# Two FFN1 panels moved ahead of two ada pieces, their first four k chunks multiplied in fp32

**Profiler page.** One profiled execution on the slowest core, in us unless ns is written; L12 is line 12 of the kernel. 1 busy time (PEld: TensorE's weight loads), 2 busy tenths in 40 slices (PEclk: granted clock), 3 DMA queues, 4 the chain that ended last, 5 costly groups with the idle time before them and its releaser, 6 DMA issues.

```text
span 393.7 us, 4508 instructions; the slowest of 8 cores (390.7 to 393.7 us)
## 1 busy us (share of the span) xinstructions
PE 356.7 (91%) x1652; PEld 283.2 (72%) x1652; DVE 320.8 (81%) x503; ACT 200.1 (51%) x311; POOL 7.5 (2%) x16
## 2 busy tenths in 40 slices
PE   3256999999999999999999999999899899989992
PEld 1225478888888888888888887875587777768881
DVE  0557884794849987978899999979899699989897
ACT  2114374444343634443624547398388677657630
POOL 0000000000000000000000020000000000000011
PEclk9996999999999999999999999999999999999997
DMA  7999999999999999998999999998999999989931
GB/s 195 322 330 342 296 344 335 313 312 306 326 330 346 330 326 337 326 335 295 320 308 299 338 333 305 323 308 280 346 320 325 354 333 334 353 251 319 336 108 65
DMA packets 14343, 121.10 MB, mean 308 GB/s; under 512 B 1457, under 2 KB 2481, under 8 KB 6258
## 3 DMA queue, kind: packets, MB, share of 16 engines
q1 hardware_dynamic: 13634, 118.33, 91.1%
q0 software_dynamic: 688, 2.49, 2.3%
HBM read 120.29 MB, written 0.52 MB: 307 GB/s over the span
## 4 chain that ended last, share of the span: by engine, by line
PE 62%; DVE 18%; DMA 14%; ACT 3%; issue 2%; SPq 1%; POOL 1%; DVEq 0%; ACTq 0%
PE ps L453 12%; PE ps L455 12%; PE ps L454 12%; DMA w_raw<-down 9%; PE ps L494 7%; PE ps L495 6%; PE ps L496 6%; DMA piece<-ada 5%; DVE piece L965 5%; DVE low L346 4%; DVE w_lo L943 2%; PE ps L479 1%; PE ps L629 1%; DVE u_lo L1021 1%; DVE stats L1041 1%
## 5 line engine op out<-in xcount | busy, mean ns | idle before, releaser
L453 PE MATMUL ps<-high,u_hi 128*128 128x512 f32 (+1 forms) x296 | 119.1, 402 | 9.5 <-DVE low L346 7.6
L346 DVE TENSOR_TENSOR low<-raw,high 128x1024 fp32r<-128x1024 f32 (+1 forms) x100 | 115.4, 1198 | 9.2 <-ACT high L735 9.0
L455 PE MATMUL ps<-high,u_lo 128*128 128x512 f32 (+1 forms) x296 | 115.5, 390 | 0.0
L454 PE MATMUL ps<-low,u_hi 128*128 128x512 f32 (+1 forms) x296 | 115.3, 390 | 0.0
L735 ACT ACTIVATE high<-raw 128x1024 fp32r<-128x1024 f32 (+1 forms) x100 | 97.8, 1040 | 4.0 <-DMA raw<-up 3.9
L965 DVE SCALAR_TENSOR_TENSOR piece<-piece,c_row 128x1024 f32<-128x1024 f32 x72 | 84.8, 1220 | 15.8 <-DMA piece<-ada 15.7
L453 PEld LDWEIGHTS ps<-high,u_hi 128*128 128x128 f32 x296 | 56.0, 189 | 23.9 <-DVE low L346 8.8
L455 PEld LDWEIGHTS ps<-high,u_lo 128*128 128x128 f32 x296 | 56.0, 189 | 11.8
L454 PEld LDWEIGHTS ps<-low,u_hi 128*128 128x128 f32 x296 | 56.2, 190 | 10.3
L943 DVE TENSOR_TENSOR w_lo<-w_raw,w_hi 128x1024 fp32r<-128x1024 f32 x40 | 47.1, 1221 | 17.8 <-ACT w_hi L745 17.7
L494 PE MATMUL ps<-w_hi,gt_hi 128*128 128x512 f32 (+1 forms) x154 | 56.3, 366 | 5.0 <-DVE gt_lo L952 5.0
(11 more groups left out here) (120 smaller groups left out, 242.5 us busy)
## 6 DMA issues: line engine op xcount, KB each, us to landing
raw<-up SPq DMA_DIRECT2D x22, 2048.0 KB, 17.7
piece<-ada SPq DMA_DIRECT2D x17, 2048.0 KB, 15.9
w_raw<-down SPq DMA_DIRECT2D x20, 1024.0 KB, 11.5
raw<-w_in SPq DMA_DIRECT2D x2, 2048.0 KB, 17.5
raw<-w_out SPq DMA_DIRECT2D x2, 2048.0 KB, 14.9
piece<-ada SPq DMA_DIRECT2D x4, 512.0 KB, 32.0
piece<-down SPq DMA_DIRECT2D x2, 1024.0 KB, 11.1
h<-x_rows SPq DMA_DIRECT2D x2, 512.0 KB, 12.2
```

Source lines behind the costliest of these rows:

```text
L346: eng.tensor_tensor(low[s][:, k, 0:n], raw[s][:, k, 0:n], high[w % HIGH][:, k, 0:n].bitcast(f32), ALU.subtract).then_inc(low_ok, 1)
L453: pe.matmul(out, x_h, high[hs][:, k, 0:n], start=(k == 0), stop=False)
L454: pe.matmul(out, x_h, low[ls][:, k, 0:n], start=False, stop=False)
L455: mm = pe.matmul(out, x_l, high[hs][:, k, 0:n], start=False, stop=(k == last))
```

**Old kernel.**

- time, median of 3 (lowest, highest): 416.62 us (396.44, 424.53)
- time of the profiled execution: 395.5 us
- its span, slowest core: 393.7 us
- busy: TensorE, VectorE, ScalarE: 356.7 (91%), 320.8 (81%), 200.1 us (51%)
- moved by DMA: 121.10 MB, mean 308 GB/s
- chain of waits: TensorE, VectorE, DMA, ScalarE: 62%, 18%, 14%, 3% of the span
- of it DMA w_raw<-down, DMA piece<-ada: 9%, 5%
- one ada product on VectorE (L965): 1220 ns mean, 72 of them
- high part, low part of 128 x 1024 (L735, L346): 1040 ns, 1198 ns mean
- busy tenths of TensorE in the first slices of 9.8 us: 3 2 5 6 9 9 9

**Reference program.**

```python
mods = c_act @ w_ada + b_ada                 # c_act = silu(c); 9 units of 1024: shift, scale, gate x 3
(sh1, sc1, gt1, sh2, sc2, gt2, sh3, sc3, gt3) = jnp.split(mods, 9, axis=-1)

u = h * (1 + sc1) + sh1
f = (silu(u @ ffn1_w1) * (u @ ffn1_w3)) @ ffn1_w2          # D = 1024, D_FF = 2816
h = layer_norm(ALPHA * h + 0.5 * (1 + gt1) * f, ln1_g, ln1_b)

u = h * (1 + sc2) + sh2                                    # mixing: attention with sinks and a window
z = u @ w_in + b_in                                        # of 128, beside a multi-scale pooling
y = concat([attention(z), pooling(z)]) @ w_out + b_out
h = layer_norm(ALPHA * h + (1 + gt2) * y, ln2_g, ln2_b)

u = h * (1 + sc3) + sh3                                    # second SwiGLU, as the first
f = (silu(u @ ffn2_w1) * (u @ ffn2_w3)) @ ffn2_w2
h = layer_norm(ALPHA * h + 0.5 * (1 + gt3) * f, ln3_g, ln3_b)
```

**Modification.** The load order becomes ada 0, ada 1, panel 0, panel 1, ada 2, ada 3. Four more ada pieces (4, 5, 10 and 11) stand one or two places ahead of where they stood. Piece 3 comes as one transfer, where it came in four. The matmuls of k chunks 0 to 3 of panels 0 and 1 read the raw panel and the fp32 input (`first_u`), one fp32 matmul each; only chunks 4 to 7 of them are split into high and low. Both panels then go on chunk by chunk together, and the last piece's groups are taken in the order 0, 2, 1, 3, so that chunk 6 has its scale and shift before chunk 7. The matmuls that kept TensorE busy between the quarters (`stay_busy`) fall away except the first four.

```diff
 
 
 LOADS = (
-    "d0 w2 d1 w3 a4 d2 w4 w5 d3 a5 w6 d4 a6 a7 d5 a8 a9 d6 w7 w8 d7 w9 a10 d8 w10 a11 d9 a12 "
+    "d0 w2 d1 a4 w3 d2 w4 a5 w5 d3 w6 d4 a6 a7 d5 a8 a9 d6 w7 w8 d7 a10 w9 d8 a11 w10 d9 a12 "
     "a13 d10 z0 z1 z2 o0 a14 o1 a15 g0 g1 g2 g3 d11 g4 d12 g5 g6 d13 a16 d14 g7 d15 g8 d16 g9 d17 d18 "
     "g10 d19 l0 m0 a17"
 )
...
 
 def stream():
 
-    order = [("ada", 0), ("ada", 1), ("w", 0), ("ada", 2), ("ada", 3), ("w", 1)]
+    order = [("ada", 0), ("ada", 1), ("w", 0), ("w", 1), ("ada", 2), ("ada", 3)]
     for load in LOADS.split():
         kind, base = KINDS[load[0]]
         order.append((kind, base + int(load[1:])))
...
 ORDER = stream()
 STREAM = [what for what in ORDER if what[0] not in ("w2", "second")]
 PLACE = {what: n for n, what in enumerate(STREAM)}
-QUARTERED = (PLACE["ada", EARLY - 1],)
+PAIRS = (0, 2, 1, 3)
+WHOLE = 4
 
 
 
...
 
         def tick(w, q):
 
-            return 4 * w + q + 1
+            return 4 * w + q + 1 - 2 * min(w + 1, FIRST)
 
 
         halves, parts = (slice(0, H), slice(H, D)), (slice(0, H), slice(H, H + 2 * P), slice(H + 2 * P, D))
         last_parts = slice(0, 2 * P), slice(2 * P, H), slice(H, D)
         PARTS = [list(zip(cols, banks)) for cols, banks in ((halves, (0, 1)), (halves, (2, 3)), (parts, (4, 5, 1)), (last_parts, (2, 3, 0)))]
         PARTS_BEFORE = [sum(len(p) for p in PARTS[:l]) for l in range(5)]
+
+        def first_u(k):
+
+            return (tmp if k < WHOLE else gate)[:, k % 4 * 2 * P:(k % 4 + 1) * 2 * P]
 
         def part_of(cols, bank):
             return ps[:, bank, 0:cols.stop - cols.start]
...
                     dst = dst[:, :, 0:width(x)]
                 else:
                     src = t["up"][1, x - G0]
-                if n in QUARTERED:
-                    for q in range(GROUPS):
-                        rows = src.shape[1] // GROUPS
-                        part = slice(q * rows, (q + 1) * rows)
-                        sp.dma_start(dst[:, part], src[:, part]).then_inc(raw_in[SLOT[n]][q], 16)
-                else:
-                    sp.dma_start(dst[:, :, :], src).then_inc(raw_in[SLOT[n]][0], 16)
+                sp.dma_start(dst[:, :, :], src).then_inc(raw_in[SLOT[n]], 16)
 
             def load_last(j):
 
...
 
             pe.wait_ge(c_ok, 1)
             stay_busy(TR + 1, 4)
-            for q in range(EARLY):
-                for tile in range(2):
-                    mm = panel_product(bank(tile), 0, tile, 2 * q, 2 * q + 2, U1, per=1, first=tile == PREV)
-                    if q == EARLY - 1:
-                        mm.then_inc(up_done, 1)
-                stay_busy(TR + 1, (0, 4, 2, 0)[q])
+
+            for w in range(FIRST):
+                n = PLACE["w", w]
+                landed(pe, n)
+                for k in range(WHOLE):
+                    pe.wait_ge(u32_ok, k + 1)
+                    for tile in range(2):
+                        pe.matmul(bank(2 * w + tile), first_u(k)[:, tile * P:(tile + 1) * P], raw[SLOT[n]][:, k], start=(k == 0), stop=False)
+            for k in range(WHOLE, KC):
+                for w in range(FIRST):
+                    for tile in range(2):
+                        mm = panel_product(bank(2 * w + tile), w, tile, k, k + 1, U1, per=1, first=tile == PREV)
+                        if k == KC - 1:
+                            mm.then_inc(up_done, 1)
             for tile in range(2):
-                panel_product(bank(2 + tile), 1, tile, 0, KC, first=tile == PREV).then_inc(up_done, 1)
                 gated_transposes(tile)
             down(0)
             gated_transposes(2)
...
             load_table(ACT.Silu)
             act.wait_ge(c_spread, 1)
             act.activation(c_row[:, :], ps[:, TR:TR + 2].rearrange("p b n -> p (b n)"), ACT.Silu).then_inc(c_ok, 1)
-            for q in range(EARLY):
-                act.wait_ge(mod_ok, 2 * (q + 1))
-                act.wait_ge(x_t, q + 1)
-
-                above(act, u_ready, 2 * q - 2)
-                for k in (2 * q, 2 * q + 1):
-                    src, m = ps[:, q, k % 2 * 2 * P:(k % 2 + 1) * 2 * P], coef[:, 0]
-                    act.activation(tmp[:, k % 4 * 2 * P:(k % 4 + 1) * 2 * P], src, ACT.Identity,
-                                   bias=m[:, 1, k:k + 1], scale=m[:, 0, k:k + 1]).then_inc(u32_ok, 1)
-                    act.activation(u_hi[:, :, k], src.rearrange("p (t n) -> p t n", t=2), ACT.Identity,
-                                   bias=m[:, 1, k:k + 1], scale=m[:, 0, k:k + 1]).then_inc(uh_ok, 1)
-                if q == 1:
-                    high_part(0, 0, 4)
-            high_part(1, 0, 4)
+            for k in range(KC):
+                act.wait_ge(early_ok, k // 2 * 2 + 2 if k < KC - 1 else KC + 2)
+                act.wait_ge(x_t, k // 2 + 1)
+                src, m = ps[:, k // 2, k % 2 * 2 * P:(k % 2 + 1) * 2 * P], coef[:, 0]
+                act.activation(first_u(k), src, ACT.Identity, bias=m[:, 1, k:k + 1], scale=m[:, 0, k:k + 1]).then_inc(u32_ok, 1)
+                act.activation(u_hi[:, :, k], src.rearrange("p (t n) -> p t n", t=2), ACT.Identity,
+                               bias=m[:, 1, k:k + 1], scale=m[:, 0, k:k + 1]).then_inc(uh_ok, 1)
+                if k == WHOLE - 1:
+                    high_part(0, 2, 4)
+                    high_part(1, 2, 4)
+                if k == KC - 2:
+                    for j in range(2):
+                        w2_high(0, j)
             silu(0)
             silu(1)
-            for j in range(2):
-                w2_high(0, j)
             gated_high(0)
             gated_high(1)
             silu(2)
...
             def ada(a, g0=0, g1=GROUPS):
 
                 n = PLACE["ada", a]
-                for g in range(g0, g1):
+                for g in PAIRS[g0:g1] if a == EARLY - 1 else range(g0, g1):
                     if a < EARLY:
                         out = coef[:, 0, g // 2, 2 * a + g % 2:2 * a + g % 2 + 1]
                     else:
                         k = unit_half(a)[0] * KC + GROUPS * unit_half(a)[1] + g
                         out = mods[:, k:k + 1]
-                    landed(dve, n, g)
+                    landed(dve, n)
                     row = piece[SLOT[n]][:, g]
                     dve.scalar_tensor_tensor(row, row, 1.0, c_row[:, :], ALU.mult, ALU.mult, accum_out=out).then_inc(ada_sum, 1)
 
             def ada_store(a):
 
                 dve.wait_ge(ada_sum, GROUPS * (a + 1))
-                if a < EARLY:
-                    for x, (unit, plus) in enumerate(((SC1, 1.0), (SH1, 0.0))):
-                        b = V_BADA + unit * KC + 2 * a
-                        y = coef[:, 0, x, 2 * a:2 * a + 2]
-                        dve.scalar_tensor_tensor(y, y, plus, vec[:, b:b + 2], ALU.add, ALU.add).then_inc(mod_ok, 1)
-                    return
                 unit, half = unit_half(a)
                 b = unit * KC + GROUPS * half
                 y = mods[:, b:b + GROUPS]
                 dve.scalar_tensor_tensor(y, y, 1.0 if unit in GATES else 0.0, vec[:, V_BADA + b:V_BADA + b + GROUPS],
                                          ALU.add, ALU.add).then_inc(mod_ok, 2)
+
+            def first_store(k0, k1):
+
+                dve.wait_ge(ada_sum, 2 * k1)
+                for x, (unit, plus) in enumerate(((SC1, 1.0), (SH1, 0.0))):
+                    b = V_BADA + unit * KC
+                    y = coef[:, 0, x, k0:k1]
+                    dve.scalar_tensor_tensor(y, y, plus, vec[:, b + k0:b + k1], ALU.add, ALU.add).then_inc(early_ok, 1)
 
             def coefs(s):
 
...
             dve.wait_ge(c_ok, 1)
             ada(0)
             dve.wait_ge(vec_in, 16)
-            ada_store(0)
+            first_store(0, 2)
             first_input(0)
             first_input(1)
             ada(1)
-            ada_store(1)
-            low_part(dve, 0, 0, 1)
+            first_store(2, 4)
             first_input(2)
             first_input(3)
-            low_part(dve, 0, 1, 4)
+            low_part(dve, 0, 2, 4)
+            low_part(dve, 1, 2, 4)
             ada(2)
-            ada_store(2)
+            first_store(4, 6)
+            first_input(4)
             ada(3, 0, 1)
-            first_input(4)
             first_input(5)
-            ada(3, 1, 4)
-            ada_store(3)
+            ada(3, 1, 2)
+            first_store(6, 7)
+            ada(3, 2, 3)
             first_input(6)
+            ada(3, 3, 4)
+            first_store(7, 8)
             first_input(7)
-            low_part(dve, 1, 0, 4)
+            w2_low(0, 0, 1)
             gate_product(0)
             gate_product(1)
-            w2_low(0, 0, 2)
+            w2_low(0, 1, 2)
             gated_low(0)
             gated_low(1)
             gate_product(2)
```

More of the change, by code:

```diff
@@ L63, in pieces_of @@
 def pieces_of(unit):
-    return EARLY + 2 * (LATE.index(unit) + 1)
+    return 2 * (LATE.index(unit) + 1)
 TAKE = {
@@ L247, in sem @@
             return ctx.enter_context(nc.semaphore(name))
```

(17 more changed lines are left out.)

**Estimate beforehand.** It took the wait for data in the first 64 us as the bound: FFN1 about 2.5 us earlier, 1.5 us kept, from 396.44 us (lowest before) and 395.5 (profiled) to 395 us. The range was 391 to 417.

**Effect.** The edit cost 4.9% of the run time.

| | before | changed |
|---|---|---|
| median of five executions | 396.44 us | 419.71 us |
| lowest, highest | 394.78, 424.53 us | 414.47, 421.62 us |
| profiled execution, its span | 395.5, 393.7 us | 415.3, 413.5 us |
| mean granted clock of the eight cores, profiled | 0.980 to 0.984 | 0.906 to 0.913 |

The ratio is 1.0486 (95% interval 1.0449 to 1.0523): 4.9% slower, where the forecast was 395 us. In both kernels some executions are longer because pairs of neighbouring cores run at a lower clock; the ratio leaves the longer ones out, but in the changed kernel all eight cores ran low in every execution.

A forecast was written before the change was run, and what follows sets the result against it.

The forecast's parts named there:

- The front: First 64 us: panel 1 lands near 37 us, the wait becomes one for the last modulation, FFN1 goes on 2.5 us earlier.
- the last input: End of the front: four products of 1.15 us, two stores and 2 us after 50.3 bring it to about 57.5.
- 60.3: End of the front: time in us when the twelve matmuls left after the last input at about 57.5 are done.
- the hand-over: End of the front: passing to the first down product may add 1 us.
- The clock term: End of the front: a reduced clock after the idle time may add 1 to 2 us.
- the gap meant for them: TensorE between 30 and 47 us, where the sixteen fp32 matmuls, 14.4 us, were to fit.
- Little of it reaches the end: FFN1: DMA engines 98 to 101% busy, same bytes, so of about 2.5 us gained 1.5 us is kept.
- The strongest other way: FFN1: a panel one 2 MB transfer (6.5 us) later comes too late for ScalarE, TensorE stalls, 399 us; slower by over 2%: 8%.
- The clock: Whole kernel: 1 to 2 us after idle time; if the spread of before, up to 424.53 us, repeats, time lies well above.

**Why the prediction was wrong.**

The main cause of the measured 4.9% is TensorE's granted clock. In the profiled execution of the changed kernel every core was granted 0.81 from about 40 to about 200 us, a value between TensorE's two levels (0.50 and 1.00), where the profile of the kernel before has 1.00 from 40 us to the end of FFN1. In its four other executions the mean clocks of the cores were 0.864 to 0.925, against 0.906 to 0.913 in this one. The same kernel, timed again on a chip where the clock held, kept 1.00 from 54 us through FFN1 but for a short fall behind one stall, and took 402.89 us instead of 419.71 (by the profiled executions, 402.64 instead of 415.3, so 12.7 us for the clock). The second cause is an order of loads that starves TensorE for 5.4 us at about 100 us; it goes with most of the 1.7% (1.0171, 1.0125 to 1.0217) by which the kernel is slower where the clock holds.

Step by step:

- **The front.** It was said that the last input would be ready at 57.5 us and that FFN1 would go on 2.5 us earlier. The last u_lo is ready at 57.4. On the chip where the clock held, the first down product started at 63.0 us, median of the cores, against 63.5 before: 0.5 us, not 2.5. The forecast's own terms (60.3, 1 to 2 for the clock, 1 for the hand-over) come to 62.3 to 63.3, which is 1.1 to 2.1 us ahead of the 64.36 it started from; the 2.5 us taken from them was too much. The clock term was real: on the slowest core, idle for 2.3 of the 4 us from 46 to 50, the granted clock was 0.67 from 50 to 54 us. The path was another than the one forecast, though: TensorE did not wait for the last input, since 21 of its 48 matmuls on chunks 4 to 7 were still ahead when that came at 56.8, and not 12. The sixteen fp32 matmuls, put at 14.4 us (each is two records, 0.90 us), took 17.05 in the changed kernel's profile and still ended at 47.3, in the gap meant for them.
- **Little of it reaches the end, since DMA is saturated.** This was the wrong side to look at. The front's gain was not lost to bandwidth but to order within the queue.
- **The strongest other way: a 2 MB transfer put ahead stops ScalarE, TensorE stalls, 399 us.** The mechanism is the one that happened where the clock held, with a wrong victim and too small a price. The forecast thought of panels 3, 5, 9 and 10. It was down block 3 (1 MB of the weights of FFN1's last product): ada piece 5 had been moved over it as well as over panel 5. On the chip where the clock held, the block was issued at 85.9 us (86.9 before) and came into use at 101.2 instead of 94.6. With all chunks split and piece 5 where the change puts it, the dies (cores 0 to 3 and 4 to 7) had median spans of 395.4 to 399.9 us; with all chunks split and piece 5 put back, timed on a chip where only some pairs kept their clock, two dies at full clock had 391.9 and 392.7 us, against 391.0 for the kernel before on that chip. With piece 5 alone put back in the changed kernel, at the low clock, the block was in use 7.5 us after its issue instead of 11.0. The price on the slowest core is the 5.4 us of idle time and 2.4 us of matmuls at the lower level behind it; by the medians the kernel is 6.7 us slower (402.89 against 396.15), where the forecast had 399, 4 us above its 395. It was named and then given too small a weight, although the load order stood in the diff: which items an entry passes could have been read off there.
- **The clock.** This is the step that failed by most. The forecast allowed 1 to 2 us for a reduced clock after idle time. It had no term for a third value, 0.81, that sets in while TensorE is fully busy. Nothing in the trace of the kernel before shows it; the spread of its three times, 396.44 to 424.53 us, did. The forecast used it to widen the range to 417 and did not ask what it was. Matmuls 0.26 us apart instead of 0.23 for 160 us are about 20 us by estimate. On one chip cores of the kernel before with a low mean clock had a median span of 412.3 us, and the others 391.9. The changed kernel's cores, all low, had 411.0. So with the low clock both kernels take about as long, the stall being hidden in it. In the first timing two of five executions of the kernel before lay above 415 us, and all five of the changed one lay above 414: two, with mean clocks of 0.906 to 0.925, at 414.47 and 415.3, and three, in which one or two pairs of cores stood lower still at 0.864 to 0.868, at 419.71 to 421.62.

What brings the clock down is only partly settled. Below, a pair of neighbouring cores counts as down when its mean clock is under 0.94. Not the fp32 matmuls alone: with every chunk split it came down in 13 of 20 pairs. Not the load order beyond 70 us, since it falls at 40. The chip, or its state at the time, counts most: the changed kernel had 20 of 20 pairs down in its first timing, on a chip that is not known, and 0 of 24 on the chip where it was timed again; with ada piece 5 put back, which acts only after 70 us, it had 20 of 20 down on a chip other than that one. There the new front was down more often (13 of 20 split, 20 of 20 with fp32) than the kernel before (8 of 28). The new front keeps TensorE dense on real data from 34 to 46 us, where the old one has about 3.5 us of it at full clock and then matmuls of the identity. That this density is the trigger is argued, not shown: the runs with other data or with a break between the panels ran on a chip on which the changed kernel kept its clock, or without the changed kernel beside them.

The Trainium skill, page "TensorE: Matmul & The Clock Gate", section "Seeing it yourself", describes a peak-current limit that takes a whole die to 13/16 of the clock when three of its cores run dense matmuls, that depends on the data, and that holds while the load lasts. The 0.81 agrees (13/16 is 0.8125). The whole die does not: pairs came down by themselves, as cores 4 and 5 at 0.908 beside cores 6 and 7 at 0.972 and 0.978 in one execution. Nor does the end: 1.00 was given back at about 200 us while the matmuls went on as densely, and in all 24 cores of three profiled executions (the changed kernel, and the two with piece 5 back) the stretch from the fall, at 37 to 43 us, to the return was 160 to 162 us long. No run here settles the part on the data.

**What to carry to other kernels.**

Before moving a load forward in one in-order queue, list every item it passes and when each is first used; a small transfer behind it (here 1 MB of down weights) can be the one that stops an in-order engine. When times of one kernel spread by 7%, find the clock of each core in the long executions before forecasting anything: a change of 2.5 us cannot be judged beside a state that costs 20 us and comes with a probability. Repeat the surprising kernel itself on a second chip before building on comparisons made on another: here four runs pointed at the fp32 matmuls, until a kernel without them came down as well on a second chip, and the changed kernel itself did not on a third.

**What the runs showed of the hardware.**

- The granted clock can stand at 0.81 for about 160 us with TensorE busy nearly throughout (40 to 202 us). Matmuls of 512 columns then start 0.26 us apart instead of 0.23. In the 24 cores of three profiled executions the fall came at 37 to 43 us and the return 160 to 162 us later, whichever of the three kernels ran.
- At 0.81 the clock still falls to the lower level behind idle time: 0.56 from 50 to 54 us on a core that was idle from 47 to 50.
- The low clock comes in pairs of cores: in every execution cores 0 and 1, 2 and 3, 4 and 5, 6 and 7 had mean clocks within 0.015 of each other. A pair can lie lower still, at 0.865, and in one execution at 0.848.
- Chips, or their states when they were used, differ in it: the kernel before had 0 of 44, 2 of 28 and 8 of 28 pairs below 0.94 on three chips.
- On a core that stalled 5.4 us in the middle of FFN1, TensorE stood at the lower level behind the stall, which cost another 2.4 us. Six of the eight cores fell so; two, with stalls of 3.7 and 2.9 us, kept 1.00.
